# The low parts of the streamed weights move from GpSimd to VectorE in a gated stick-breaking attention layer

**Profile.** The page is one execution under the profiler, slowest core; times in us unless marked ns, Lnnn a source line. Parts: engine busy times, 40 slices in busy tenths (PEclk is TensorE's granted clock), DMA queues, the critical chain, the costliest instruction groups (busy, mean ns, idle before and its releaser), DMA issues.

```text
span 294.7 us, 4276 instructions; the slowest of 8 cores (289.3 to 294.7 us)
## 1 busy us (share of the span) xinstructions
PE 269.6 (91%) x1708; PEld 244.2 (83%) x1708; DVE 158.2 (54%) x227; ACT 134.1 (46%) x240; POOL 104.5 (35%) x61
## 2 busy tenths in 40 slices
PE   4899499999999999999979999999989999998590
PEld 4788399999888999988859999888769999886380
DVE  0365234972559903225967705117958534468846
ACT  2663628554476435317516244319426154447120
POOL 1440564260954506172604114342605052353300
PEclk9799869999999999999979999999979999999697
DMA  5989680405123201200530103001960203200002
GB/s 117 288 306 257 217 274 13 142 1 216 48 98 142 73 0 41 103 0 2 214 142 3 71 2 142 0 2 22 290 260 2 71 13 131 71 3 1 0 2 71
DMA packets 7220, 28.40 MB, mean 96 GB/s; under 512 B 800, under 2 KB 1696, under 8 KB 5664
## 3 DMA queue, kind: packets, MB, share of 16 engines
q1 hardware_dynamic: 7200, 28.12, 29.5%
HBM read 27.59 MB, written 0.52 MB: 95 GB/s over the span
## 4 chain that ended last, share of the span: by engine, by line
PE 69%; DVE 9%; DMA 8%; issue 7%; ACT 4%; POOL 1%; SPq 0%; DVEq 0%; ACTq 0%
PE ps L438 30%; PE ps L381 18%; PE ps L462 7%; DMA x_raw<-in_xT 5%; DVE keep L815 5%; PE ps L538 5%; PE ps L499 3%; PE ps L515 3%; DMA w_raw<-in_w_qg 3%; PE ps L556 3%; ACT w_hi L597 1%; POOL w_lo L946 1%; DVE wt L837 1%; ACT x_hi L597 1%; ACT take L679 1%
## 5 line engine op out<-in xcount | busy, mean ns | idle before, releaser
L946 POOL TENSOR_TENSOR w_lo<-w_raw,w_hi 128x2048 fp32r<-128x2048 f32 (+2 forms) x18 | 63.3, 3518 | 96.4 <-ACT w_hi L597 96.3
L438 PE MATMUL ps<-w_hi,x_hi 128*128 128x256 f32 x256 | 73.4, 287 | 0.0
L438 PE MATMUL ps<-w_hi,x_lo 128*128 128x256 f32 x256 | 72.5, 283 | 0.0
L438 PE MATMUL ps<-w_lo,x_hi 128*128 128x256 f32 x256 | 72.5, 283 | 0.0
L438 PEld LDWEIGHTS ps<-w_lo,x_hi 128*128 128x128 f32 x256 | 49.3, 193 | 0.3
L438 PEld LDWEIGHTS ps<-w_hi,x_hi 128*128 128x128 f32 x256 | 49.3, 192 | 0.3
L438 PEld LDWEIGHTS ps<-w_hi,x_lo 128*128 128x128 f32 x256 | 49.1, 192 | 0.0
L381 PE MATMUL ps<-x_hi,w_hi 128*128 128x512 f32 x112 | 45.6, 417 | 3.4 <-ACT x_hi L597 3.4
L381 PE MATMUL ps<-x_hi,w_lo 128*128 128x512 f32 x112 | 44.3, 406 | 0.0
L381 PE MATMUL ps<-x_lo,w_hi 128*128 128x512 f32 x112 | 44.1, 405 | 0.0
L815 DVE TENSOR_TENSOR_SCAN keep<-keep,first 128x512 f32<-128x512 f32 (+1 forms) x24 | 37.3, 1554 | 4.5 <-ACT take L679 4.4
(11 more groups left out here) (99 smaller groups left out, 413.4 us busy)
## 6 DMA issues: line engine op xcount, KB each, us to landing
w_raw<-in_w_qg SPq DMA_DIRECT2D x8, 1024.0 KB, 5.0
w_raw<-in_w_v SPq DMA_DIRECT2D x4, 1024.0 KB, 6.2
w_raw<-in_w_out SPq DMA_DIRECT2D x8, 512.0 KB, 6.1
x_raw<-in_xT SPq DMA_DIRECT2D x7, 512.0 KB, 7.6
w_raw<-in_w_k SPq DMA_DIRECT2D x6, 512.0 KB, 5.0
x_raw<-in_xT SPq DMA_DIRECT2D x2, 256.0 KB, 6.5
x_raw<-in_xT_own SPq DMA_DIRECT2D x1, 512.0 KB, 5.9
x_raw<-in_ln_g SPq DMA_DIRECT2D x1, 512.0 KB, 7.6
```

The lines of the kernel that those rows point to most:

```text
L438: mm = nc.tensor.matmul(ps[:, PROJ[kt // 2 % 2], at:at + V_COLS], x, w, start=(k == 0 and product == 0), stop=(k == KT - 1 and product == 2))
L946: nc.gpsimd.tensor_tensor(w_lo[:, cols], w_raw[:, cols], w_hi[:, cols].bitcast(F32), ALU.subtract).then_inc(w_split[part], 1)
```

**Timings so far.**

| | before |
|---|---|
| median of 3 runs | 298.43 us (297.68 to 298.76) |
| profiled execution, slowest core | 294.7 us (cores 289.3 to 294.7) |
| TensorE matmul busy | 269.6 us, 91% |
| VectorE busy | 158.2 us, 54%, 227 instructions |
| ScalarE busy | 134.1 us, 46% |
| GpSimd busy | 104.5 us, 35%, 61 instructions |
| GpSimd `w_lo` of w_in, L946 | 63.3 us in 18 |
| mean granted TensorE clock of the cores | 0.954 to 0.976 |

**Reference program.**

```python
proj = jnp.einsum('bsd,de->bse', x, w_in)
q, k, v, g = jnp.split(proj, 4, axis=-1)           # then split into 16 heads
z = jnp.einsum('bhqd,bhkd->bhqk', qb, kb) * scale   # per block of queries
past = key position < query position
log_1mb = jnp.where(past, jax.nn.log_sigmoid(-z), 0.0)
rev_cs = lax.cumsum(log_1mb, axis=-1, reverse=True)
log_w = jax.nn.log_sigmoid(z) + rev_cs - log_1mb
o = jnp.where(past, jnp.exp(log_w), 0.0) @ v
y = jnp.einsum('bse,ed->bsd', o * jax.nn.silu(g), w_out)
out = layer_norm(alpha * x + y, ln_g, ln_b)
```

**Modification.** Inside the loop, VectorE computes the low part of every block of weights in one whole instruction, at the same place in the step list at which GpSimd did it: ten of 128x2048, six of 128x1024 for k (there VectorE had 384 columns and GpSimd 640), and all eight of w_out (VectorE had three of them). GpSimd keeps the pieces of the first two pairs' k weights, the heads of the first q/gate and v weights, and the gates. Semaphores are renamed to fit: who waits for a low part now waits on `w_split` or `wo_split` of VectorE.

```diff
+        def wait_split(engine, part, n):
+            if part == K_ and n < GROUP:
+                engine.wait_ge(piece_split, GROUP * (len(PIECES) - 1) + n + 1)
+            elif n == 0:
+                engine.wait_ge(head_split[part], 1)
+                engine.wait_ge(tail_split[part], 1)
+            else:
+                engine.wait_ge(w_split[part], n - GROUP + 1 if part == K_ else n)
...
         # VectorE
-            def w_tail_low(n, part):
+            def w_low(n, part):
+                dve.wait_ge(w_hi_done[part], hi_count(part, n))
+                cols = W_COLS[part]
+                nc.vector.tensor_tensor(w_lo[:, cols], w_raw[:, cols], w_hi[:, cols].bitcast(F32),
+                                        ALU.subtract).then_inc(w_split[part], 1)
...
             for step, p, i in STEPS:
-                if step == "split_wo" and p in DVE_WO:
+                if step == "split_wo":
                     wo_low(p)
-                elif step == "split_wo" and p == WO_ORDER[1]:
-
-                    dve.wait_ge(res_hi_done, 1)
-                    nc.vector.scalar_tensor_tensor(res_lo, res, ALPHA, res_hi.bitcast(F32), ALU.mult,
-                                                   ALU.subtract).then_inc(res_split, 1)
-                elif step == "split_w" and i == K_ and p >= GROUP:
-                    w_tail_low(p, K_)
+                    if p == WO_ORDER[1]:
+
+                        dve.wait_ge(res_hi_done, 1)
+                        nc.vector.scalar_tensor_tensor(res_lo, res, ALPHA, res_hi.bitcast(F32), ALU.mult,
+                                                       ALU.subtract).then_inc(res_split, 1)
+                elif step == "split_w":
+                    w_low(p, i)
...
         # GpSimd
-            w_low(0, QG_)
-            w_low(0, V_)
+            w_head_low(QG_)
+            w_head_low(V_)
             for step, p, i in STEPS:
-                if step == "split_w":
-                    w_low(p, i)
-                elif step == "split_wo" and p in POOL_WO:
-                    wo_low(p)
-                elif step == "gate" and p < PAIRS - 1:
+                if step == "gate" and p < PAIRS - 1:
                     gate(pool, nc.gpsimd, p)
```

More of the change, by code:

```diff
@@ L52 @@
 TAILS = tuple(slice(head.stop, whole.stop) for head, whole in zip(HEADS, W_COLS))
-FIRST_SHARED = (0, GROUP, 0)
-LAST_SHARED = (0, PAIRS - 1, 0)
 PIECE_STARTS = (0, 2, 4)
@@ L81 @@
 STORES = (slice(0, HALF), slice(HALF, 3 * DM // 4), slice(3 * DM // 4, DM))
-POOL_WO = (0, 1, 3, 2, 7)
-DVE_WO = (4, 5, 6)
 def schedule():
@@ L206, in stick_breaking_rows @@
         w_split = [sem(f"w_split_{n}") for n in ("qg", "k", "v")]
+        piece_split = sem("piece_split")
+        head_split = [sem(f"head_split_{n}") for n in ("qg", "k", "v")]
         cleared = sem("cleared")
@@ L234, in stick_breaking_rows @@
         wo_hi_done = sem("wo_hi_done")
-        wo_split_pool = sem("wo_split_pool")
-        wo_split_dve = sem("wo_split_dve")
+        wo_split = sem("wo_split")
         y_done = sem("y_done")
@@ L248, in k_parts, with hi_count @@
             return CHUNKS * p + (1, CHUNKS)[h]
-        def split_count(part, n):
+        def hi_count(part, n):
             return n + 1 if part != K_ else n + 1 + GROUP * (len(PIECES) - 1)
+        def wait_split(engine, part, n):
[6 more added lines that the diff above has]
+                engine.wait_ge(w_split[part], n - GROUP + 1 if part == K_ else n)
         def wo_parts(e):
@@ L315, in load_w @@
                 if before >= 0:
-                    sp.wait_ge(w_split[part], split_count(part, before))
-                    if FIRST_SHARED[part] <= before <= LAST_SHARED[part]:
-                        sp.wait_ge(tail_split[part], before - FIRST_SHARED[part] + 1)
+                    wait_split(sp, part, before)
                 source = (w_qg, w_k, w_v)[part]
@@ L361, in _ @@
                     part = (QG_, QG_, K_, V_, V_)[e]
-                    sp.wait_ge(w_split[part], split_count(part, (GROUPS if part == V_ else PAIRS) - 1))
-                    if part == K_:
-                        sp.wait_ge(tail_split[K_], PAIRS - GROUP)
+                    wait_split(sp, part, (GROUPS if part == V_ else PAIRS) - 1)
                 else:
-                    sp.wait_ge(wo_split_pool, POOL_WO.index(WO_PLACE[e]) + 1)
+                    sp.wait_ge(wo_split, WO_ORDER.index(WO_PLACE[e]) + 1)
                 sp.dma_start(wo_raw(e), w_out[e]).then_inc(wo_loaded[e], 16)
@@ L398, in first_pairs @@
                         if k in PIECE_STARTS and product < 2:
-                            pe.wait_ge(w_split[K_] if product else w_hi_done[K_], GROUP * PIECE_STARTS.index(k) + p + 1)
+                            pe.wait_ge(piece_split if product else w_hi_done[K_], GROUP * PIECE_STARTS.index(k) + p + 1)
                         w = (k1_hi, k1_lo) if p else (w_hi[:, W_COLS[K_]], w_lo[:, W_COLS[K_]])
@@ L405, in keys @@
                 if piece == 0:
-                    pe.wait_ge(w_split[K_], split_count(K_, p))
-                    pe.wait_ge(tail_split[K_], p - GROUP + 1)
+                    wait_split(pe, K_, p)
                     if p % GROUP or p == GROUP:
@@ L421, in project_v @@
                 if kt == 0:
-                    pe.wait_ge(w_split[V_], split_count(V_, g))
-                    if g == 0:
-                        pe.wait_ge(tail_split[V_], 1)
+                    wait_split(pe, V_, g)
                 if kt in (0, 2):
@@ L444, in project_qg @@
                 if piece == 0:
-                    pe.wait_ge(w_split[QG_], split_count(QG_, p))
+                    wait_split(pe, QG_, p)
                     if p == 0:
-                        pe.wait_ge(tail_split[QG_], 1)
                         pe.wait_ge(x_lo_done, KT + 2)
@@ L546, in output @@
                 pe.wait_ge(gated_split, e + 1)
[L547 to L550, removed]
+                pe.wait_ge(wo_split, WO_ORDER.index(e) + 1)
                 wo_hi, wo_lo = wo_parts(e)
@@ L765, in x_low, with w_tail_low @@
                                         ALU.subtract).then_inc(x_lo_done, 1)
-            def w_tail_low(n, part):
-                dve.wait_ge(w_hi_done[part], split_count(part, n))
+            def w_tail_low(part):
+                dve.wait_ge(w_hi_done[part], 1)
                 cols = TAILS[part]
@@ L849, in wo_low @@
                 hi, lo = wo_parts(e)
-                nc.vector.tensor_tensor(lo, halves(wo_raw(e)), hi.bitcast(F32), ALU.subtract).then_inc(wo_split_dve, 1)
+                nc.vector.tensor_tensor(lo, halves(wo_raw(e)), hi.bitcast(F32), ALU.subtract).then_inc(wo_split, 1)
             nc.vector.memset(keep[:, :, 0:1], 0.0)
@@ L862, in _ @@
                 x_low(n)
-            w_tail_low(0, QG_)
-            w_tail_low(0, V_)
+            w_tail_low(QG_)
+            w_tail_low(V_)
             dve.wait_ge(consts_loaded, 32)
@@ L939, in piece_low, with w_head_low @@
                 nc.gpsimd.tensor_tensor(lo[:, PIECES[n]], raw[:, PIECES[n]], hi[:, PIECES[n]].bitcast(F32),
[L940 to L945, removed]
+                                        ALU.subtract).then_inc(piece_split, 1)
+            def w_head_low(part):
+                pool.wait_ge(w_hi_done[part], 1)
+                cols = HEADS[part]
                 nc.gpsimd.tensor_tensor(w_lo[:, cols], w_raw[:, cols], w_hi[:, cols].bitcast(F32),
[L947 to L953, removed]
+                                        ALU.subtract).then_inc(head_split[part], 1)
             for n in range(len(PIECES)):
```

**After the run.** Change in run time: -3.8%.

| | before | after |
|---|---|---|
| median | 298.28 us (297.68 to 298.76, 4 runs) | 286.28 us (285.81 to 286.99, 4 runs) |
| ratio, 95% interval | | 0.9622 (0.9564 to 0.9679) |
| span of the profiled execution | 294.7 us | 284.6 us |
| spans of the eight cores, mean | 291.4 us | 281.7 us |
| TensorE busy | 269.6 us | 265.4 us |

The account below looks back on a forecast made before the run. TensorE, busy 91% of the span, was taken to set the pace in mid-loop, with remaining stalls hanging on VectorE. 298.4 - 11.2 = 287.2 us, raised to 288.2 for other cores; range 285.0 to 292.5.

Parts of the forecast that it names:

- The stall in mid-loop: Even pair, two places: GpSimd's 4.60 us low part stretches a VectorE product to 5.01; TensorE's 2.0 us stall goes.
- VectorE's new bill: Even pair: VectorE pays about 2.45 us per 2048 columns; turned low half done by 147.5, 0.65 us to spare.
- The clock behind the stall: Behind each mid-loop stall: low clock of 0.66 probably goes, 1.6 us; with the stall 3.6 us, twice 7.2.
- The last pair: End of kernel: two w_out parts cost VectorE 2.45 us, but stretched products shrink; end about 4 us earlier.
- Odd pairs for nothing: Odd pairs: the added 2.45 us falls into VectorE gaps of 3 to 5 us and costs nothing.
- The last microsecond: Whole kernel: 287.2 raised to 288.2 us because other cores dip less in clock and win less.
- The sum of 11.2 us: Whole kernel: total saving, 7.2 us mid-loop and about 4 in the last pair, taken from 298.4 us.
- The way to slower: VectorE's in-order queue: ten 2.45 us blocks delay low halves some 1.5 us in six pairs; about 304 us, chance 0.05.

**Why the prediction was right, and where its terms were off.**

The prediction was 288.2 us (285.0 to 292.5), faster; measured were 286.28 us and a ratio of 0.9622. The main cause is that a GpSimd subtraction holds back VectorE instructions with two SBUF inputs, at places where TensorE is about to need VectorE's next results. Moving only the two q/gate low parts in mid-loop brought the kernel from 298.8 to 290.7 us, and moving only the two w_out low parts of the last pair brought it to 294.79 us. Putting idle GpSimd subtractions back at the two mid-loop places in the changed kernel made it 300.65 us, though nothing waits for them; 10 us earlier the same idle work left it at 287.04 us.

- **The stall in mid-loop.** I said that GpSimd's 4.60 us low part stretches a 0.69 us product to 5.01 us, and that the delay runs through VectorE's queue into a 2.04 us wait of TensorE. Right: the product is back at 0.69 us and the wait is gone, at both places.
- **VectorE's new bill.** I said that the low part costs VectorE about 2.45 us behind the products, and that the low half of the turned attention weights still comes 0.65 us before TensorE asks for it. It took 2.29 us; allowing for the 0.96 us by which this execution runs later, the products ended at 143.85 (143.8 said) and the turned half at 147.4 (147.5 said). Right, with a margin of only about half a microsecond.
- **The clock behind the stall.** I added 1.6 us for the granted clock of 0.66 after the stall, 3.6 us per place in all. After the change TensorE runs there without a gap at 1.00, and a period (two pairs, one of these places) is 4.05 us shorter. The clock's term was right where the low clock came: the block of projections behind the stall took 4.34 us and takes 2.75, 1.59 less. The missing 0.45 us is in the stop. TensorE got there 0.23 us late, behind a wait of 0.38 us for GpSimd's low part of k's weights, and its first transposes after the stall took 0.63 us instead of 0.43, at a clock of 1.00. I left both out. The clock is also not the same for all: on four of the eight cores it stayed at 1.00 behind the first of the two stalls.
- **The last pair.** I said 4 us. On the profiled core it is 2.89 us, from 22.49 to 19.60 between the pair's first scores and the norm, and 2.9 in the mean of the eight cores; moving the two w_out low parts alone gave 3.6 us by the ratio, with an interval of about 2 to 5. VectorE's part came nearly as forecast: the products with v start 3.57 us earlier (11.75 us behind the first scores, before 15.32). The mis-sized term is the clock. TensorE still waits 2.23 us for the low half of the turned weights, and the granted clock is then 0.50 until about 271.5 us, which now covers most of the 16 products with v. They take 2.87 us, against 2.18 before, when the clock was back at 0.95 in the microsecond from 281. At a clock of 1.00 they take 2.05 us, and the pair 18.6: that is the 4 us, and three of the eight cores had it.
- **Odd pairs for nothing.** I said that the added 2.45 us falls into VectorE's gaps there. Right: from 156 to 200 us, most of an odd pair, TensorE is busy for 44.00 of 44.00 us in both kernels, at a clock of 1.00.
- **The last microsecond.** The sum gave 287.2 and I said 288.2, since other cores with less of a clock dip should win less. They do: the eight spans fell by 9.7 us in the mean, and the slowest by 10.1. The step that failed is to take this off the time. The time is that of the slowest core, which had both dips before the change and lost them; the median fell by 12.0 us, and 287.2 was the better number.
- **The sum of 11.2 us** was close partly by luck. The two mid-loop places gave 8.1 us where I said 7.2, the last pair 2.9 where I said 4; the errors cancel to 0.2.
- **The way to slower**, VectorE's in-order queue, did not come. My 304 us for it does not follow from its terms: 1.5 us in each of six pairs on top of 298.4 us is 307.4. It was the right one to watch: with a GpSimd subtraction still at the two places the queue does pay for both, and that kernel took 300.65 us, 0.7% more than the one before (interval 0.4 to 1.1%).

The Trainium skill, in "SBUF — State Buffer", section "Who interferes with whom", says that a VectorE instruction with two SBUF inputs contends with a GpSimd instruction that reads SBUF, that the port pair they share is an exclusive lock and issue order decides who blocks, and that with at most one SBUF input, outside VectorE's 2-port modes, there is no contention. The traces agree: 5.01 and 5.66 us for instructions that began 0.14 and 0.03 us behind GpSimd's, and 0.69 us for one with a PSUM input in the middle of GpSimd's 4.60. No run here tells GpSimd's reading from its writing, since every subtraction did both.

**What to carry to other kernels.**

When two engines share a resource, weigh where an instruction stands before what it costs: four of 21 moved instructions brought all of the gain that can be measured, and the same 4.6 us of GpSimd work costs nothing in one place and some 6 us ten microseconds later. Look for instructions whose longest duration is far above their median (0.69 against 5.01 us), see what ran on the partner engine at that moment, and price the delay only where TensorE stops for it. Then add the low clock that can follow a stop: where it came, it cost 1.6 us behind a stop of 2.0, so a margin of half a microsecond that lets TensorE run on can be worth nearly twice the wait. And look at the other cores before you take the clock of one for granted: half of them had no dip behind the same stop.

**What the runs showed of the hardware.**

- A held-back instruction runs its own time almost whole after the release. GpSimd's 4.60 us ended at 146.47 and the 0.69 us product at 147.02; the idle one ended at 146.61 and the 1.22 us scan at 147.69. The recorded duration is wait and work together, so VectorE's busy share was too high by some 20 us.
- It goes both ways, by who starts first. In the kernel after, GpSimd's gate products of 128 columns, 0.46 us alone, took 1.32 and 1.38 us beside VectorE's low part of k's weights and its scan, which had begun 0.28 and 0.35 us earlier:

```profile
155.54 1.28 DVE L774 TENSOR_TENSOR w_lo<-w_raw,w_hi 128x1024 fp32r<-128x1024 f32 x1 [0.34 <-ACT w_hi L593]
155.82 1.32 POOL L305 TENSOR_TENSOR gated<-o_whole,silu 128x128 f32<-128x128 f32 x1
156.75 1.48 DVE L818 TENSOR_TENSOR_SCAN keep<-keep,first 128x513 f32<-128x513 f32 x1
157.10 1.38 POOL L306 TENSOR_TENSOR gated_hi<-o_whole,silu 128x128 fp32r<-128x128 f32 x1
```

- In the kernel before, a turned low half with one input in PSUM took its 0.69 us right inside GpSimd's 4.60 us from 110.82:

```profile
110.82 4.60 POOL L946 TENSOR_TENSOR w_lo<-w_raw,w_hi 128x2048 fp32r<-128x2048 f32 x1 [8.47 <-ACT w_hi L597]
112.50 0.69 DVE L837 TENSOR_TENSOR wt<-ps,wt 128x512 fp32r<-128x512 f32 x1 [5.51 <-ACT wt L597]
```

- A bf16 output made GpSimd's subtraction of 2048 columns no faster: 4.61 us, against 4.60 in fp32r.
- TensorE's clock behind a stop is not fixed by the length of the stop. After idle times of 2.00 to 2.05 us in the kernel before, the first of the two stops was followed by a granted clock of 0.50 (1.2 GHz) for some 3.4 us on four cores, and by none on the other four (periods of 64.65 against 63.06 us). With the idle GpSimd work, two idle times of 3.88 us on one core made its periods 6.8 and 5.6 us longer; over the eight cores a place cost 5.4 to 6.9 us.
